# First layer's projections in the order q0 q1 k0 v0 k1 v1 q2 k2 v2 q3 k3 v3, with the attention steps issued between their product groups

**Trace summary.** One profiled execution on the slowest core, in us unless ns is written; L12 is line 12 of the kernel. 1 busy time (PEld: TensorE's weight loads), 2 busy tenths in 40 slices (PEclk: granted clock), 3 DMA queues, 4 the chain that ended last, 5 costly groups with the idle time before them and its releaser, 6 DMA issues.

```text
span 2618.0 us, 43371 instructions
## 1 busy us (share of the span) xinstructions
PE 2574.1 (98%) x17000; PEld 2287.9 (87%) x17000; DVE 1688.2 (64%) x2582; ACT 1093.9 (42%) x1560; POOL 445.0 (17%) x491
## 2 busy tenths in 40 slices
PE   8999999999999999999999999999999999999999
PEld 6888888867888888888889889989999999998999
DVE  6766747466674474675574876666866666675565
ACT  4222224265422222321223674345655555565453
POOL 4000024122500003400004232020201201100210
PEclk9999999999999999999999999999999999999999
DMA  7554523411253252354452225445433554542554
GB/s 297 169 184 154 190 106 132 159 65 49 97 197 132 97 202 79 129 197 149 146 191 76 88 76 190 177 153 222 164 128 125 182 192 173 194 160 81 180 188 156
DMA packets 64762, 394.40 MB, mean 151 GB/s; under 512 B 7552, under 2 KB 9056, under 8 KB 29664
## 3 DMA queue, kind: packets, MB, share of 16 engines
q1 hardware_dynamic: 43872, 317.17, 33.9%
q0 software_dynamic: 20192, 73.21, 8.5%
q10 hardware_dynamic: 544, 1.88, 0.2%
HBM read 391.19 MB, written 1.05 MB: 150 GB/s over the span
## 4 chain that ended last, share of the span: by engine, by line
PE 89%; DVE 5%; ACT 3%; issue 1%; DMA 1%; POOL 1%; SPq 0%; DVEq 0%; ACTq 0%; POOLq 0%
PE banks L459 24%; PE banks L461 23%; PE banks L460 23%; DVE wlo L384 2%; ACT whi L376 2%; PE banks L479 1%; PE banks L481 1%; PE banks L480 1%; PE banks L1787 1%; PE banks L1774 1%; DMA scale_start<-in_w_mod_scale 1%; PE banks L598 1%; PE banks L599 1%; PE banks L600 1%; PE banks L1763 1%
## 5 line engine op out<-in xcount | busy, mean ns | idle before, releaser
L384 DVE TENSOR_TENSOR wlo<-raw,whi 128x2048 fp32r<-128x2048 f32 (+1 forms) x262 | 641.0, 2447 | 341.1 <-ACT whi L376 341.0
L376 ACT CAST whi<-raw 128x2048 fp32r<-128x2048 f32 (+1 forms) x264 | 533.8, 2022 | 387.4 <-PE banks L461 355.3
L459 PE MATMUL banks<-uhi,whi 128*128 128x512 f32 (+2 forms) x1520 | 552.4, 363 | 2.9 <-DVE sums L2091 1.5
L460 PE MATMUL banks<-ulo,whi 128*128 128x512 f32 (+2 forms) x1520 | 551.3, 363 | 0.0
L461 PE MATMUL banks<-uhi,wlo 128*128 128x512 f32 (+2 forms) x1520 | 551.3, 363 | 0.0
L459 PE MATMUL banks<-u2hi,whi 128*128 128x256 f32 x1248 | 351.5, 282 | 2.1 <-DVE wlo L384 2.0
L460 PE MATMUL banks<-u2lo,whi 128*128 128x256 f32 x1248 | 348.5, 279 | 0.0
L461 PE MATMUL banks<-u2hi,wlo 128*128 128x256 f32 x1248 | 348.3, 279 | 0.0
L643 DVE SCALAR_TENSOR_TENSOR squares<-mod_slot,crow 128x1024 f32<-128x1024 f32 x256 | 313.3, 1224 | 31.0 <-DMA mod_slot<-in_w_mod 7.7
L459 PEld LDWEIGHTS banks<-uhi,whi 128*128 128x128 f32 x1520 | 285.6, 188 | 54.1 <-issue 1.8
L461 PEld LDWEIGHTS banks<-uhi,wlo 128*128 128x128 f32 x1520 | 285.6, 188 | 50.1
(11 more groups left out here) (482 smaller groups left out, 4885.3 us busy)
## 6 DMA issues: line engine op xcount, KB each, us to landing
raw<-in_ffn_in SPq DMA_DIRECT2D x132, 1024.0 KB, 4.8
raw<-in_ffn_out SPq DMA_DIRECT2D x48, 1408.0 KB, 6.2
mod_slot<-in_w_mod POOLq DMA_DIRECT2D x128, 512.0 KB, 3.7
raw<-in_w_merge SPq DMA_DIRECT2D x32, 1024.0 KB, 4.8
raw<-in_w_in SPq DMA_DIRECT2D x26, 1024.0 KB, 4.7
raw<-in_na_qkv SPq DMA_DIRECT2D x12, 1024.0 KB, 4.7
raw<-in_w_out SPq DMA_DIRECT2D x8, 1024.0 KB, 4.7
raw<-in_wa_qkv SPq DMA_DIRECT2D x6, 1024.0 KB, 4.8
```

The lines of the kernel that those rows point to most:

```text
L376: act.copy(whi[u % 2][:, 0:unit_size[u]], raw[u % 2][:, 0:unit_size[u]]).then_inc(hi_done, 1)
L384: dve.tensor_tensor(wlo[u % 2][:, 0:n], raw[u % 2][:, 0:n], whi[u % 2][:, 0:n].bitcast(F32), ALU.subtract).then_inc(lo_done, 1)
L459: pe.matmul(out, w_hi, x_hi[:, k, 0:T], start=(n == 0), stop=False)
L460: pe.matmul(out, w_hi, x_lo[:, k, 0:T], start=False, stop=False)
```

**Timings so far.**

- median of three runs: 2618.7 us (2616.21 to 2619.35)
- the profiled execution, first to last instruction (span; the page gives no other time for it): 2618.0 us
- PE busy / DVE / ACT / POOL, whole span: 98% / 64% / 42% / 17%
- projections of `L0`, third to twelfth unit: about 429 to 544 us
- attention of `L0`: 544 to 626.5 us
- PE busy, 543 to 627 us: 78.7 of 84.0 us

**Reference program.**

```python
qkv = (u_lat @ w_qkv)                      # 256 x 1024 @ 1024 x 3072
kvc = (u_ctx @ w_qkv[:, D_MODEL:])
# latents: a window in a 4 x 64 grid (with a relative bias) and all context keys
s_win = einsum(q_r, k_r) + bias;  s_ctx = einsum(q_r, kc)
p = softmax(concatenate([s_win, s_ctx]))
o = p_win @ v_r + p_ctx @ vc
y_lat = o @ w_o
# context: attends to all context keys
y_ctx = softmax(qc @ kc.T) @ vc @ w_o
```

**Patch.**

- The twelve units become one phase `L0.qkv` in the order q0 q1 k0 v0 k1 v1 q2 k2 v2 q3 k3 v3; the weights are laid out in that order on the host.
- After unit v0 the remaining eight units are cut into 16 product groups each, three matmuls of 512 columns or six of 256 (`na_group_pe`). Steps 0 to 7 have four groups each, steps 8 to 23 six, steps 24 to 31 none (`na_groups`). In a step they stand in three places: behind the scores, behind the transposes of side 0, and behind those of side 1. Steps 25 to 31 have products of `L0.wo`'s first unit instead, one chunk a step; its second unit follows the attention, and the last chunk of both comes at the end.
- Banks: the units from k0 on use banks 0 and 1 alone, one for each half; scores use 2 to 5, transposes 6, values 7. With one transpose bank a wide step's second side waits until ACT has copied out the first, and with one value bank a pair's values wait for the previous pair's split.
- The attention's results go to `q_parts` and `k_parts` (the memory of `qT` and `kT` chunks that are no longer read), since `uhi` and `ulo` are still in use.
- Modulation chunks 60 to 65 move to the evictions of the feed-forward's last phase (`L0.ffn0.out1`, three in each of its first two units), 66 to 69 between the splits of units k0, v0 and k1, chunk 70 behind the maximum of step 0 and chunk 71 behind the probabilities of step 0. Their unused products go to `full_u` or a slot. POOL loads 66 and 67, then the first pair's bias, adds the mask, and only then loads 68 to 71.

```diff
+NA_UNITS = (("q", 0), ("q", 1), ("k", 0), ("v", 0), ("k", 1), ("v", 1),
+        ("q", 2), ("k", 2), ("v", 2), ("q", 3), ("k", 3), ("v", 3))
...
-for j, what in enumerate("qkv"):
-    phases[f"L0.{what}"] = Phase("na_qkv", 4 * j, 4, KC)
+phases["L0.qkv"] = Phase("na_qkv", 0, len(NA_UNITS), KC)
...
+MOD_FIRST = {..., "L0.ffn0.in1": 44, "L0.ffn0.out1": 60, "L0.qkv": 66, "L0.ffn1.in0": 72, ...}
...
-MODS_PER_UNIT = {"L0.ffn0.out0": 3, "L0.k": 2, "L1.ffn0.out0": 2}
+MODS_PER_UNIT = {"L0.ffn0.out0": 3, "L1.ffn0.out0": 2}
+MODS_IN_HALF = 6
...
-    split_hi(act, u0 + 1)
+    if s != 2:
+        split_hi(act, u0 + 1)
...
-        if i or name not in ("M0.wo", "M1.wo"):
+        if i or name not in ("L0.wo", "M0.wo", "M1.wo"):
...
+        if name == "L0.ffn0.out1":
+            for n in range(MODS_IN_HALF // 2):
+                mod_products(dve, MOD_FIRST[name] + MODS_IN_HALF // 2 * i + n, unread=full_u)
...
+    return 2 + 2 * (n % 2) + side if tag == "L0" else 4 * ((n + 1) % 2) + side
...
+    if n % NA_STEPS_A_UNIT == 0:
+        pe.wait_ge(evicted, na_unit("k", n // NA_STEPS_A_UNIT) + 1)
...
+NA_STEPS_A_UNIT = 8
+NA_OVERLAPPED = 4
+def na_unit(kind, i):
+    return phases["L0.qkv"].u0 + NA_UNITS.index((kind, i))
+def na_groups(n):
+    if n < 8:
+        return (1, 2, 1) if n % 4 < 2 else (2, 0, 2)
+    if n < 24:
+        return (2, 2, 2) if n % 4 < 2 else (3, 0, 3)
+    return (0, 0, 0)
...
+def na_group_pe(pe, j, g):
+    u, (kind, i) = phases["L0.qkv"].u0 + j, NA_UNITS[j]
+    half = g // 8
+    if g == 0:
+        pe.wait_ge(lo_done, u + 1)
+        if j == 2:
+            pe.wait_ge(evicted, u - 1)
+        else:
+            pe.wait_ge(*ACT_.at("first half evicted", j - 1))
+    if g == 8:
+        pe.wait_ge(evicted, u if j > 2 else u - 1)
+    if kind != "v":
+        out, k = banks[:, half, :], g % 8
+        w_hi, w_lo = cols(whi, u, k, half * P, half * P + P), cols(wlo, u, k, half * P, half * P + P)
+        pe.matmul(out, w_hi, uhi[:, k, :], start=(k == 0), stop=False)
+        pe.matmul(out, w_hi, ulo[:, k, :], start=False, stop=False)
+        mm = pe.matmul(out, w_lo, uhi[:, k, :], start=False, stop=(k == KC - 1))
+    else:
+        tile = g // 4
+        ts = slice(tile * P, tile * P + P)
+        out = banks[:, half, (tile % 2) * 256:(tile % 2) * 256 + 256]
+        for k in (2 * (g % 4), 2 * (g % 4) + 1):
+            pe.matmul(out, uhi[:, k, ts], cols(whi, u, k, 0, 256), start=(k == 0), stop=False)
+            pe.matmul(out, uhi[:, k, ts], cols(wlo, u, k, 0, 256), start=False, stop=False)
+            mm = pe.matmul(out, ulo[:, k, ts], cols(whi, u, k, 0, 256), start=False, stop=(k == KC - 1))
+    if g % 8 == 7:
+        mm.then_inc(product, 1)
+def na_out_chunk_pe(pe, i, k):
+    u = phases["L0.wo"].u0 + i
+    if k == 0:
+        pe.wait_ge(lo_done, u + 1)
+        pe.wait_ge(evicted, phases["L0.wo"].u0)
+    pe.wait_ge(*DVE_.at("L0", "out", k))
+    for half in range(2):
+        mm = chunk_product(pe, u, half, k, q_parts, k_parts, T2)
+        if k == KC - 1:
+            mm.then_inc(product, 1)
+def na_transposes_pe(pe, steps, n, side):
+    w = steps[n]["n"]
+    if n >= 1 and side == 0:
+        pe.wait_ge(*ACT_.at("L0", "probs_t", n - 1))
+    if w == T2 and side == 1:
+        pe.wait_ge(*ACT_.at("L0", "first probs_t", n))
+    pe.wait_ge(*DVE_.at("L0", "probs", n, side))
+    at = side * S if w == S else 0
+    for j in range(w // P):
+        mm = pe.transpose(banks[:, 6, at + j * P:at + (j + 1) * P], probs(n, side)[:, j * P:(j + 1) * P], ident)
+    mm.then_inc(*PE_.up(("L0", "transposed", n, side)))
+def na_values_pe(pe, steps, n):
+    t = steps[n]
+    pe.wait_ge(*ACT_.at("L0", "probs_t", n))
+    if n % NA_STEPS_A_UNIT == 0:
+        pe.wait_ge(evicted, na_unit("v", n // NA_STEPS_A_UNIT) + 1)
+    if t["first"] and t["group"] >= 1:
+        pe.wait_ge(*DVE_.at("L0", "out", t["group"] - 1))
+    last = t["n"] // P - 1
+    for j in range(last + 1):
+        for side, tile in enumerate(t["tiles"]):
+            p0, a = tile["at"]
+            mm = pe.matmul(banks[p0:p0 + HD, 7, a:a + P], tile["v"][j],
+                           probs_t(n, side, t["most"])[:, j * P:(j + 1) * P], start=(j == 0), stop=(j == last))
+    mm.then_inc(*PE_.up(("L0", "values", n)))
+def na_pe(pe):
+    ph, steps = phases["L0.qkv"], na_steps()
+    first_two_units_pe(pe, ph, 1)
+    for g in range(16):
+        na_group_pe(pe, 2, g)
+    for g in range(16):
+        if g == 6:
+            scores_pe(pe, "L0", steps, 0)
+        if g == 9:
+            scores_pe(pe, "L0", steps, 1)
+        na_group_pe(pe, 3, g)
+    d = 16 * NA_OVERLAPPED
+    for n in range(len(steps)):
+        if n + 2 < len(steps):
+            scores_pe(pe, "L0", steps, n + 2)
+        for place, groups in enumerate(na_groups(n)):
+            for _ in range(groups):
+                na_group_pe(pe, d // 16, d % 16)
+                d += 1
+            if place == 1 and 25 <= n < 31:
+                na_out_chunk_pe(pe, 0, n - 25)
+            if place < 2:
+                na_transposes_pe(pe, steps, n, place)
+        if n == len(steps) - 1:
+            na_out_chunk_pe(pe, 0, KC - 2)
+        if n:
+            na_values_pe(pe, steps, n - 1)
+    for k in range(2):
+        na_out_chunk_pe(pe, 1, k)
+    na_values_pe(pe, steps, len(steps) - 1)
+    for k in range(2, KC - 1):
+        na_out_chunk_pe(pe, 1, k)
+    for i in range(2):
+        na_out_chunk_pe(pe, i, KC - 1)
+    out_in_parts_pe(pe, phases["L0.wo"], KC, q_parts, k_parts, 2)
...
+def na_probs_t_act(act, steps, n):
+    w = steps[n]["n"]
+    if n >= 2:
+        act.wait_ge(*PE_.at("L0", "values", n - 2))
+    if w == S:
+        act.wait_ge(*PE_.at("L0", "transposed", n, 1))
+        both = (full_u, mod_slot[:, 1].rearrange("p (a b) -> p a b", a=2))[n % 2]
+        act.copy(both[:, :, 0:S], banks[:, 6, :].rearrange("p (a b) -> p a b", a=2))\
+            .then_inc(*ACT_.up(("L0", "probs_t", n)))
+        return
+    for side in range(2):
+        act.wait_ge(*PE_.at("L0", "transposed", n, side))
+        act.copy(probs_t(n, side, T2), banks[:, 6, :])\
+            .then_inc(*ACT_.up(("L0", "probs_t" if side else "first probs_t", n)))
+def na_act(act):
+    u0, steps = phases["L0.qkv"].u0, na_steps()
+    N = len(steps)
+    for j in range(NA_OVERLAPPED):
+        split_hi(act, u0 + j + 1)
+        na_evict_act(act, j, 0)
+        if j == NA_OVERLAPPED - 1:
+            exps_act(act, "L0", steps, 0)
+        na_evict_act(act, j, 1)
+    split_hi(act, u0 + NA_OVERLAPPED + 1)
+    for n in range(1, N + 2):
+        if n < N:
+            exps_act(act, "L0", steps, n)
+        if n <= N:
+            na_probs_t_act(act, steps, n - 1)
+            for j, half in na_halves_done(n - 1) if n - 1 < N else ():
+                na_evict_act(act, j, half)
+                if half:
+                    split_hi(act, u0 + j + 2)
+        if n >= 2 and steps[n - 2]["last"]:
+            t = steps[n - 2]
+            act.wait_ge(*PE_.at("L0", "values", n - 2))
+            act.copy(q_parts[:, t["chunk"], :], banks[:, 7, :]).then_inc(*ACT_.up(("L0", "out", t["group"])))
+def na_dve(dve):
+    u0, steps = phases["L0.qkv"].u0, na_steps()
+    N, mod = len(steps), MOD_FIRST["L0.qkv"]
+    split_lo(dve, u0 + 2)
+    mod_products(dve, mod, unread=full_u)
+    split_lo(dve, u0 + 3)
+    mod_products(dve, mod + 1, unread=full_u)
+    mod_products(dve, mod + 2, unread=full_u)
+    mod_products(dve, mod + 3, unread=full_u)
+    split_lo(dve, u0 + 4)
+    for n in range(N + 3):
+        if n < N:
+            dve.wait_ge(*PE_.at("L0", "scores", n))
+            attention_max_dve(dve, "L0", steps, n)
+        if n == 0:
+            mod_products(dve, mod + 4, unread=full_u)
+        if 1 <= n <= N:
+            m = n - 1
+            i = 2 * (m % 2)
+            total, inv = small[:, 4 + i:6 + i], small[:, 12 + i:14 + i]
+            dve.wait_ge(*ACT_.at("L0", "exp", m))
+            dve.reciprocal(inv, total).then_inc(*DVE_.up())
+            dve.wait_ge(*DVE_.here())
+            for side, t in enumerate(steps[m]["tiles"]):
+                pr = probs(m, side)[:, 0:t["n"]]
+                dve.tensor_scalar(pr, pr, inv[:, side:side + 1], None, ALU.mult)\
+                    .then_inc(*DVE_.up(("L0", "probs", m, side)))
+        if n == 1:
+            mod_products(dve, mod + 5, unread=mod_slot[:, 0].rearrange("p (a b) -> p a b", a=2))
+            split_lo(dve, u0 + NA_OVERLAPPED + 1)
+        if n >= 3 and steps[n - 3]["last"]:
+            t = steps[n - 3]
+            dve.wait_ge(*ACT_.at("L0", "out", t["group"]))
+            dve.tensor_tensor(k_parts[:, t["chunk"], :], banks[:, 7, :], q_parts[:, t["chunk"], :].bitcast(F32),
+                              ALU.subtract).then_inc(*DVE_.up(("L0", "out", t["group"])))
+        if 2 <= n < N + 2:
+            for j, half in na_halves_done(n - 2):
+                if half:
+                    split_lo(dve, u0 + j + 2)
+        if n == 11:
```

(58 more changed lines are left out.)

38 lines of the change are left out of this document (15 added, 23 removed), and 2 rows, old and new, of the table VECTORS_AFTER.

**Forecast.** PE, busy 98%, was taken as the bound, leaving only 6.0 us of attention waits to win. New waits 14.3, shape changes 1.2 and clock 1.7, less 6.0, made +11.2 us: 2630 us, range 2614 to 2640.

**Effect.** New time over old: 1.0051, so slower.

The changed kernel takes 2631.4 us (median of 4 runs, 2630.29 to 2634.26), the kernel before 2619.0 on the same chip: ratio 1.0051, 95% interval 1.0036 to 1.0065. The profiled span went from 2618.0 to 2628.6 us.

What follows compares the result with a forecast made beforehand.

Steps and rivals of the forecast that it cites:

- Changes of what PE does: Steps 0 to 23: switching between array shapes costs 0.05 us a step, 1.2 us; three changes a step before and after.
- groups hide the changes: Rival, chance 0.13: groups hide three shape changes of 0.18 us in 24 steps, 13 us gained: 2616 us.
- every insertion pays: Rival, chance 0.07: all 66 insertions cost 0.19 us each, 12.5 us instead of 1.2: 2641 us.
- (a): Before v0: PE waits 0.7 us for DVE's split of v0, which now follows chunk 66; bounds 0 to 2.
- (b): Before scores 2: PE waits 3.1 us for step 0's exponentials, late through chunk 68's load behind POOL's additions; bounds 0 to 6.
- (c): Step 0: PE waits 2.3 us for the first probabilities, with chunk 70 on DVE ahead of them.
- (d): Step 1: PE waits 2.1 us for its probabilities, behind DVE's second side, chunk 71 and split of v1.
- Clock: Behind the long waits PE's clock falls to 1.2 GHz: one fall counted, 1.7 us lost; bounds none to four (6.8).
- (e): Step 4, at a unit's end: PE's second side waits 0.5 us for ACT's copy of the first side's transposes.
- (f): Step 24, without groups or chunk: PE waits 2.6 us for ACT after v3's last group; bounds 1 to 3.
- (g): End of `L0.wo`'s first two units: PE waits 2.95 us for the cast and split of the third unit's weights.
- a start hidden behind other work: Rival, chance 0.22: POOL's additions run freely, step 24's chain is shorter, no clock fall; waits 8.8 us: 2622 us.

Runs made afterwards that it cites:

- x_all: Changed kernel with four modulation chunks moved to the feed-forward, `L0.wo` chunks begun in step 24 and its first unit finished earlier, three small reorderings: 2615.63 us.
- x_behind: Changed kernel with the last product group of each of the first 24 steps' third place issued behind the values instead of ahead: 2637.92 us.
- x_merged: Changed kernel with all product groups ahead of the transposes in the twelve steps of 256 keys among the first 24: 2635.09 us.
- x_pool68: Changed kernel with POOL issuing the load of chunk 68 before the additions of the first pair of bias tables: 2629.43 us.
- x_mods: Changed kernel with four of six modulation chunks moved from the q, k, v units to the feed-forward's second half, no POOL load behind bias additions: 2624.95 us.
- x_wo: Changed kernel with the last chunk of `L0.wo`'s first unit issued after chunks 2 and 3 of its second unit, not 2 to 6: 2628.67 us.
- x_step24: Changed kernel with `L0.wo`'s first-unit chunks begun in step 24 instead of 25, and the second unit's first chunk in step 31: 2628.02 us.

**Why the prediction came true, step by step.**

- **The 6.0 us to win.** Right in kind: 4.66 of them lie from 470 to 612 us and went to 0.32. x_all, with all but 0.3 of the waits gone, is 3.9 faster in the stretch, so some 2 of the 6.0 don't arrive.
- **Changes of what PE does, +1.2.** Net 0.5 in steps 8 to 23 (0.03 a step; 107.45 us for 106.96 of scores, transposes and values as before and groups at 0.70, those of v units at 0.715), right in sign. The reason, three changes before and three after, is confirmed by x_behind and x_merged: a run that makes a fourth change costs 0.20, one that leaves the three as they are costs nothing. The rival "groups hide the changes" falls, and so does "every insertion pays". (The first of them would have been level with the kernel before at 10.0 / 72 = 0.14 us a change, not at 0.16.) The sum has no term for the chunks of `L0.wo` that stand alone, 0.9 in x_all.
- **(a) 0.7**: 0.74. **(b) 3.1**: 458.82 - 454.93 = 3.9. The chain is the predicted one: load at 444.8 (444.3), chunk 68 at 448.8 (448.0), maximum at 456.0 (455.4). The additions took 7.2 us. x_pool68 shows the queue as a cause, with 1.65 us for one of the two loads; x_mods shows that without the chunks wait (b) is gone.
- **(c) 2.3 and (d) 2.1**: as waits they are 1.0 and 0, but DVE is the bound as predicted, and slow matmuls fill what would have been waits. The row of DVE that makes step 1's first probabilities, and PE's transposes of them:

```profile
467.91 1.38 DVE L2025 TENSOR_SCALAR sums<-sums,small 128x512 f32<-128x512 f32 x2
468.54 0.63 PE L1887 MATMUL banks<-k,sums 128*128 128x128 f32 x4
```

The row holds both sides, so the first is done near 467.91 + 0.69 = 468.6, 12.6 us behind the maximum of step 0 (predicted 12.9), and PE comes just then. Steps 0 and 1, from scores 2 to scores 4, last 13.84 us here, 13.83 in x_wo and 13.84 in x_pool68, though the clock from 456 to 464 us was 0.70, 0.65 and 0.58; in x_all, without waits, they last 10.29. That makes 3.55 us for c, d and the fall at the start together, against 4.4 for c and d alone.
- **Clock 1.7**: 1.4 us, after step 24 (scores 26 to 28 against x_wo). The fall at the start, 0.70 from 456 to 464 us and 0.88 from 464 to 472, slowed PE's work by 2.6 to 2.9 us (step 0 without its noted wait is 7.35 us, in x_mods 4.71, in x_all 4.49), but only in place of the waits above. In x_step24, x_behind and x_merged it lasted longer (0.72 to 0.78 from 464 to 472 us) and the two steps took 0.5 to 1.1 us more (x_behind's include two more changes of shape).
- **(e) 0.5**: 0.3. **(f) 2.6**: 2.7. **(g) 2.95**: 3.1, and x_wo takes away just that.
- Sum: a 0.7, b 3.9, c and d with the fall on top of them 3.6, e 0.3, f 2.7, g 3.1, together 14.3 (14.3); clock 1.4 (1.7), shapes 0.5 (1.2), won -6.0: 10.2, against a stretch 11.7 longer and a forecast of 11.2. Of the 1.5 that are missing 0.9 is the chunks that stand alone, and the rest is open. So the mechanism is the predicted one; that the single terms' errors cancel (b 0.8 too low, c and d 0.8 too high) is luck.

That a start hidden behind other work would give 2622 was a fair rival: x_mods, which takes b and four of DVE's chunks away from the start, takes 2625, with 1.5 us of wait before v0, 0.95 in step 0, and f and g still there.

**What to carry to other kernels.**

Here interleaving two stages won the idle time of the bound engine only once the side queues were laid out again. Look where a helper queue (POOL) issues a load behind arithmetic, where an engine has a weight cast ahead of the operation that the bound engine waits for, and where two units that used to end apart now end together. Each of these here was a place or an order of instructions, and moving them turned 12 us of loss into 3 of gain. Count the changes of shape (whole array, 64 rows, 64 columns) in a step, not the interruptions: a whole-array group beside whole-array transposes adds none and was free, one between values and scores adds one and cost 0.2 us, though the shape changes there anyway.

**What the runs showed of the hardware.**

- The same wait of 2.5 us in step 24 was followed by no fall of the clock (x_wo), by one that slowed PE by 1.4 us (the kernel after: 0.79 over 8 us), by one of 2.7 (x_mods: 0.62 and 0.95 over 8 us each) and by one of 2.9 (x_pool68: 0.90 and 0.68), each read from scores 26 to 28 against x_wo's 9.03 us. Up to there x_wo and the kernel after are the same program. No run shows what decides it. So a single profile can be off: x_mods' profiled execution took 2630.6 us, its median 2624.95. x_all has no fall in the first 1750 us but one at the start, the kernel before has two (near 680 and 1488 us).
- The mean clock of a stretch overstates what a fall costs when PE is idle in part of it: 0.70 and 0.88 over 8 us each would make 3.4 us, PE waited 0.9 us within that fall, and its work was slowed by 2.6 to 2.9.
- POOL's additions beside DVE's products slow both: four took 7.2 us instead of 2.83, the products 1.57 to 1.75 instead of 1.22, the split 2.81 instead of 2.29. The Trainium skill ("SBUF — State Buffer", SBUF: two separate sides) says that of two such instructions the one that starts first keeps the other out until it is done. The trace agrees on both sides: POOL lost 4.4 us over four additions, DVE 0.3 to 0.5 us an instruction. In x_pool68, where the split of v0 (438.08) began before the first addition (439.00), the split took 2.28 us and lost nothing.
- PE lost 0.18 us between transposes and values (0.53 for 0.35), and 0.20 by a run of groups put between values and scores. The Trainium skill ("TensorEngine Tiling (Array Packing)", Key Properties) says that a change of the tiling mode drains the array. The trace agrees: a fourth change in a step cost 0.20 us, a run that made no further change cost nothing (6.90 and 6.91).
